# A two-layer SSD / pooling / PEER kernel: two 2 MB pooling matrices are loaded after the last dense v block is asked for, not among the last 64

**Profile.** One profiled execution on the slowest core, in us unless ns is written; L12 is line 12 of the kernel. 1 busy time (PEld: TensorE's weight loads), 2 busy tenths in 40 slices (PEclk: granted clock), 3 DMA queues, 4 the chain that ended last, 5 costly groups with the idle time before them and its releaser, 6 DMA issues. The chain is left out here.

```text
span 3426.5 us, 37268 instructions
## 1 busy us (share of the span) xinstructions
PE 3186.7 (93%) x12568; PEld 2125.0 (62%) x12568; DVE 2655.5 (77%) x4997; ACT 1079.6 (32%) x2526; POOL 1421.4 (41%) x1341
## 2 busy tenths in 40 slices
PE   7999999979999989999898897899989999899896
PEld 2556555544788878766664333688878866665342
DVE  2688888860699979997788666499988998788666
ACT  3243333330121149400483002121128700286000
POOL 1233333320123355446656652022345546755664
PEclk9999999989999999999999998999999999999998
DMA  5232322332558899999999996367899999999997
GB/s 220 74 104 99 105 99 99 106 134 74 196 188 299 302 376 342 347 378 392 389 357 373 410 404 258 138 218 255 298 347 354 330 381 384 409 353 355 409 409 309
DMA packets 246718, 948.76 MB, mean 277 GB/s; under 512 B 28288, under 2 KB 28416, under 8 KB 241280
## 3 DMA queue, kind: packets, MB, share of 16 engines
q0 software_dynamic: 147456, 536.94, 41.8%
q1 hardware_dynamic: 97056, 387.43, 30.5%
q10 hardware_dynamic: 2016, 22.02, 1.7%
HBM read 939.99 MB, written 6.29 MB: 276 GB/s over the span
## 5 line engine op out<-in xcount | busy, mean ns | idle before, releaser
L551 POOL DMA_INDIRECT mod_row<-in_u,ids x512 | 618.5, 1208 | 1184.8 <-DVE dots L1732 776.9
L1219 PE MATMUL psum<-v_blk,w_blk 128*128 128x512 f32 x2048 | 936.6, 608 | 52.0 <-DMA v_blk<-in_v 46.6
L924 PE MATMUL psum<-h_d,u_blk 128*128 128x256 f32 x4096 | 920.6, 383 | 22.0 <-DMA u_blk<-in_ut 21.0
L924 PEld LDWEIGHTS psum<-h_d,u_blk 128*128 128x128 f32 x4096 | 778.8, 192 | 163.6 <-issue 30.7
L1321 DVE SCALAR_TENSOR_TENSOR y_acc<-v_ring,wts,y_acc 128x1024 f32<-128x1024 f32 x508 | 653.1, 1286 | 170.0 <-DMA v_ring<-in_v,ids 164.5
L1732 DVE CUSTOM_DVE_ANT_0 mod_row<-mod_row,h_row 128x1024 f32<-128x1024 f32 x512 | 624.8, 1224 | 114.7 <-DMA mod_row<-in_u,ids 110.0
L1219 PEld LDWEIGHTS psum<-v_blk,w_blk 128*128 128x128 f32 x2048 | 386.3, 194 | 513.7 <-issue 399.8
L559 POOL DMA_INDIRECT v_ring<-in_v,ids x512 | 593.1, 1158 | 264.1 <-issue 148.0
L924 PE MATMUL psum<-h_t,w_blk 128*128 128x512 f32 (+3 forms) x1184 | 446.3, 535 | 5.2 <-ACT h_t L635 5.2
L924 PEld LDWEIGHTS psum<-h_t,w_blk 128*128 128x128 f32 (+1 forms) x1184 | 225.1, 193 | 199.1 <-issue 188.0
L822 ACT ACTIVATE w_blk<-psum 128x512 f32<-128x512 f32 x128 | 75.9, 593 | 852.1 <-PE psum L924 852.1
(11 more groups left out here) (229 smaller groups left out, 3070.1 us busy)
## 6 DMA issues: line engine op xcount, KB each, us to landing
u_blk<-in_ut SPq DMA_DIRECT2D x256, 512.0 KB, 6.5
v_blk<-in_v SPq DMA_DIRECT2D x256, 512.0 KB, 6.8
w_blk<-in_mod_wt SPq DMA_DIRECT2D x80, 512.0 KB, 3.4
w_blk<-in_q_w SPq DMA_DIRECT2D x12, 2048.0 KB, 8.7
w_blk<-in_xbc_w ACTq DMA_DIRECT2D x7, 2048.0 KB, 9.5
w_blk<-in_mod_w SPq DMA_DIRECT2D x4, 2048.0 KB, 18.0
w_blk<-in_out_w SPq DMA_DIRECT2D x4, 2048.0 KB, 7.8
mod_row<-in_u,ids POOLq DMA_INDIRECT x512, 8.0
```

What stands on the lines that cost most here:

```text
L551: pool.indirect_dma_start(u_buf[k % RING], None, a["u"], bass.IndirectOffsetOnAxis(ids[:, i:i + 1], 0)).then_inc(u_full[k % RING], 16)
L924: ins = mm(dst, lhs(j), rhs(j), start=(j == 0), stop=(j == k - 1))
L1219: ins = mm(psum[:, 4 + 2 * t + h, :], w_blk[:, V_SLOTS[i], t * P:(t + 1) * P], v_blk[:, k % DRING, h * 512:(h + 1) * 512], start=(i == 0), ...
```

**Old kernel.**

| what | value |
|---|---|
| median of three runs | 3428.41 us |
| profiled execution, own time / span | 3428.54 / 3426.5 us |
| TensorE (PE) busy | 3186.7 us, 93% |
| VectorE (DVE) busy | 2655.5 us, 77% |
| ScalarE (ACT) busy | 1079.6 us, 32% |
| GpSimd (POOL) busy | 1421.4 us, 41% |
| transfers | 948.76 MB, mean 277 GB/s |
| of them gathers, queue q0 | 536.94 MB |
| of them direct loads, queue q1 | 387.43 MB |

**Task.**

```python
def pool_mixer(h, w, scale, on_grid):          # layer 1
    hg = h.reshape(b, rows, GRID_W, POOL_GROUPS, POOL_GROUP_DIM)
    for g, k in enumerate((2, 4, 8, 16)):      # window mean over both axes, minus the token
        ...
        outs.append(s / cnt[..., None] - xg)
    y = jnp.einsum('b...gc,gcd->b...gd', jnp.stack(outs, axis=-2), w).reshape(b, l, D_MODEL)
    return y * scale

def peer(x, q_w, keys, u, v):                  # both layers
    ...                                        # idx, g: top 16 of 128*128 experts per head, 8 heads
    a = jax.nn.gelu(jnp.einsum('td,thkd->thk', xb, u[idx]))
    return jnp.einsum('thk,thkd->td', g * a, v[idx])

for i in range(2):
    h = modulate(x, norm_w[i, 0], m[0], m[1])
    y = ssd_mixer(h, ...) if i == 0 else pool_mixer(h, pool_w[0], pool_scale[0], True)
    x = x + m[2] * y
    x = x + m[5] * peer(modulate(x, norm_w[i, 1], m[3], m[4]), peer_q_w[i], peer_keys[i], peer_u[i], peer_v[i])
return rmsnorm(x, final_norm_w)
```

**Modification.** The two loads of the pooling matrices leave the loop over the v blocks and come behind it. There SyncE waits until block 125 of 128 has been used, then issues both, and goes on with the rows of `mod_b`. Bytes, destinations and the semaphores that TensorE waits on are as before.

```diff
@@ def peer_loads(layer), at the end of: for i in range(SPARE + DRING, NKEY) @@
                             sp.dma_start(pool_row, rows(a["pool_scale"])).then_inc(in_row, 16)
                         else:
                             sp.dma_start(nw_two[:, 0:D], rows(a["final_norm_w"])).then_inc(in_fin, 16)
-                    if layer == 0 and i in (HALF + 32 + DRING, HALF + 48 + DRING):
-                        m = (i - HALF) // 16 - 2
-                        sp.wait_ge(vb_done, HALF + 16 * (m + 2))
+                if layer == 0:
+                    sp.wait_ge(vb_done, NKEY - DRING)
+                    for m in range(2):
                         weights(m, a["pool_m"][m], 4096)
                 sp.wait_ge(u_done, (layer + 1) * STEPS)
                 if layer == 0:
```

**Forecast.** Full DMA transfers were taken as the limit in layer 0's last v blocks. The smaller gain, 10.5 us, less 0.5 given back, took 10 us off 3428.4: 3418 us, 8 times in 10 between 3410 and 3427.

**Effect.** Change in run time: -0.44%.

| | before | after |
|---|---|---|
| median | 3428.97 us (6 runs, 3422.72 to 3432.98) | 3413.07 us (6 runs, 3409.32 to 3419.45) |
| profiled execution, own time / span | 3428.54 / 3426.5 us | 3412.86 / 3410.8 us |
| ratio of the times, 95% interval | | 0.9956 (0.9942 to 0.997) |

The kernel is 15.9 us faster by the medians, 15.1 by the ratio (10 to 20). The traces agree within 0.6 us until the last v blocks of layer 0 and differ by 14.2 us when the pooling layer begins; the last 1.5 us of the spans' difference lie in layer 1. Only the order of SyncE's loads differs between the two kernels.

The account below looks back on a forecast made before the run.

Parts of the forecast that it names:

- TensorE sets the end of the stage, the gathers have some slack: Last dense v blocks of layer 0: VectorE waits 6.27 us for the last dense product, so the gathered side has slack.
- both prices: Last v blocks of layer 0: TensorE could gain 13.6 us; 4.2 MB less at 402 GB/s is 10.4 us; the smaller taken.
- the transfers stay full: Last v blocks of layer 0: DMA share 1.02 at 402 GB/s, so the gain is held to 10.5 us.
- What was to be given back: Behind the last v block: 4.2 MB ahead of six bias rows, the sixth 0 to 2 us late; 0.5 us taken off.
- The matrices cause no wait where they are used: Pooling layer: matrices asked for near 2092, landed by about 2110, wanted only at 2130 after the gain; no wait.
- The way to the other side: V stage ends no sooner as gathers take freed transfer time; bias rows hold VectorE some 4 us: 3432 us; slower 0.04.

**Why the prediction was right in direction and range, and 4 to 6 us short in size.**

**The cause.** The kernel became 15.9 us faster (3428.97 to 3413.07 us, ratio 0.9956, 0.9942 to 0.997) because 4.2 MB left a stretch in which the transfers are full, and went behind the last v block, where the transfers would otherwise stand nearly idle. With the matrices left out of the changed kernel the DMA share there is 0.00 (2100 to 2105 us) and 0.26 (2105 to 2110). In the full stretch the matrices' bytes delay TensorE's v blocks. TensorE's account, over the same 272 matmuls of the two traces:

| | in all | waiting | working |
|---|---|---|---|
| before (1976.02 to 2111.99) | 135.97 us | 11.8 | 124.2 |
| after (1976.57 to 2097.79) | 121.22 us | 2.0 | 119.2 |
| difference | 14.75 us | 9.8 | 5.0 |

The waits are the price of the bytes: 4.2 MB at 402 GB/s are 10.4 us. With the same bytes in the same stretch in eight pieces of 512 KB TensorE still waited 10.2 us, and with both matrices in the gathers' queue 9.7 us, and those kernels took 3427.32 and 3424.52 us, against 3426.13 before.

The work is the price of the clock. After each wait of 5 us TensorE did five matmuls in 4 us, and went at twice that pace a little later. The windows of the kernel before, ahead of the second wait, right behind it, and later (busy us and counts of PE first, then PEld, DVE, ACT, POOL; granted clock, DMA share, GB/s):

```profile
2057.00:2062.40 5.40, 4.92 (x11) 1.65 (x10) 2.96 (x3) 2.73 (x4) 2.68 (x2) 1.00 1.04 435
2067.50:2071.50 4.00, 4.00 (x5) 1.83 (x6) 2.14 (x2) 0.00 (x0) 1.87 (x2) 0.50 1.03 410
2072.00:2080.00 8.00, 8.00 (x20) 3.46 (x20) 6.00 (x5) 0.00 (x0) 5.95 (x5) 1.00 1.00 384
```

The 4 us behind the first wait (2002.2 to 2006.2) read the same: five matmuls at 0.50. The granted clock of 0.50 is the 1.2 GHz level; at the pace of the third row (20 matmuls in 8 us) five matmuls take 2 us. The Trainium skill describes this in "TensorE: Matmul & The Clock Gate", section "HAM oscillation — how this bites in real kernels": waits for transfers inside a loop of matmuls let the gate go back to half rate. The trace agrees, in the second row. With the eight pieces no wait was over 1.4 us, and the clock of the stage was 1.00.

In this layout the loads could only move later. Other than the section on the kernel before says, the matrices go into 32 slots of `w_blk`, 32 to 63, which the v blocks 80 to 111 (counted from 0) still read. The place of the first is free when 96 blocks have been used, that of the second when 112 have.

**TensorE sets the end of the stage, the gathers have some slack.** Right. VectorE waited 6.27 us for the last dense product before and 0.76 us after. What slack the gathers had is nearly used up: they end 8.7 us sooner (2093.26 against 2101.96), the v blocks 14.2.

**The term of the sum that was mis-sized.** The prediction had both prices, 13.6 us for TensorE's waits and its slower matmuls, and 10.4 us for the relief in bytes, and took the smaller, since "the transfers stay full". That step failed: the stage's end moved by 14.2 us. Both parts of the price that it set aside were near: 9.8 us of waits (it had read 9.95) and 5.0 of slower work (3.7). The bytes' price is a wait of TensorE, and the time at half clock comes on top of it. In that time the transfers don't stand still: from 2071.5 to 2080 us, behind the second wait, the gathers' queue moved 2.46 MB and the v blocks' 0.82, against 2.27 and 1.21 in the changed kernel. The gathers had slack, so this didn't help the end. And the transfers did not stay full to the end of the stage. In the kernel before the DMA share was 0.84 from 2100 to 2105 us (270 GB/s), and TensorE worked from 2084.00 to 2111.99 without a wait for them. A limit by bytes binds only as long as the bytes are what the last engine waits for.

**What was to be given back.** The prediction took off 0.5 us, as the sixth row of `mod_b` might come late behind 4.2 MB. It did come late: VectorE's first addition moved by only 11.5 us (2111.22 against 2122.76). But before the change these additions waited for TensorE's products one by one, and ended at 2127.90; after it the products were there, all four ran in 2.48 us and ended at 2113.70, 14.2 us sooner. With the matrices left out of the changed kernel altogether it took 3412.61 us, the same within the intervals.

**The matrices cause no wait where they are used.** Right. They were asked for at 2087.80, the transfers were through by 2110 (a DMA share of 0.01 from there to 2126), and the first pooling product ran at 2125.87, released by VectorE.

**The way to the other side**, that the gathers take up the freed time and the v blocks end no sooner, didn't come about: TensorE got 145 matmuls done from 1987 to 2052 us instead of 131.

**The rest.** 14.2 us of the 15.9 (15.7 in the profiled spans) are traced to this stage. The last 1.5 us lie in layer 1, which took 1305.6 to 1311.6 us in the traces of the six full kernels; no run ties them to the change. The size of the whole is no surer than that: against 27 later runs of the kernel before (median 3426.13) the changed kernel's 3413.07 is 13.1 us less, and the changed kernel without the matrices, taken together with those 27, is 13.5 us less.

**What stays open.** How much of the 14.2 us is due to the form of the loads alone, whole or in pieces. Loading the matrices in pieces closed the layer 3.7 us sooner in the trace of the full kernel and 5.6 us in the kernel that ends after the pooling layer, whose times differ by 8.0 us; but the times of the full kernel show nothing (1.0006, 0.9996 to 1.0016). Part of what TensorE gained there (5.5 us in the full kernel's trace) was lost at once, as the gathers then closed the layer. Where the full kernel loses the rest wasn't found; in its trace layer 1's part took 1311.3 us against 1309.3. That the bytes had to leave the stretch for most of the gain is clear of this: neither pieces nor the other queue gained by 0.3%, and moving one of the two matrices gained 6.2 us (0.9981, 0.9972 to 0.9991).

**What to carry to other kernels.**

Look for loads that nobody needs yet in a stretch with a DMA share near 1, and for a stretch soon after it in which the share is low; count the move as bytes over the measured rate. Here neither the other queue nor smaller pieces changed that part much (9.7 and 10.2 us of waits against 11.8). Then add, not compare, what the waits cost besides themselves: here each wait of 5 us on TensorE cost some 2 us more at half clock, and TensorE was the engine that ended last. And where two chains share the transfers, read the slack of the other one first, as it sets how much of the gain comes through. Here VectorE's wait of 6.27 us for TensorE showed that slack, and 0.76 us of it was left.

**What the runs showed of the hardware.**

- Two 2.1 MB loads in the gathers' queue delayed the loads of the other queue nearly as if they stood in their own: TensorE waited 9.7 us in all, against 11.8 with the loads in its own queue and 2.0 without them.
- The same 4.2 MB in loads of 512 KB gave eight waits of at most 1.4 us at a granted clock of 1.00; as two loads of 2.1 MB they gave two waits of 5 us, each with 4 us at a granted clock of 0.50 behind it.
